# Column sums of the side products in a two-block layer kernel: ones matmuls read by VectorE instead of transposes copied by ScalarE

## The diff under test

`side_total` keeps its place and its wait. Instead of a transpose of each block it makes a matmul with the block as stationary operand and one column of ones as moving operand: the result is one column of 128 sums, and the 4 or 8 columns of a chunk lie side by side in one bank. `side_end` waits for TensorE and reads these columns from the bank. `side_columns` and its calls on ScalarE are gone, and with them the semaphore `side_col` and seven links a chunk. The tile `side_cols` stays in place under another name, so no other tile moves.

```diff
-'act_in0_conv': 7, 'act_in0_ret': 7,
+'act_in0_conv': 0, 'act_in0_ret': 0,
...
+        def side_totals(chunk):
+
+            return aux[side_bank[chunk] if isinstance(chunk, int) and chunk in only_x else 2]
...
-                        if k == 0 and (name == "in0_ret" or name == "in0_conv" and cs > 0):
-                            side_columns(side_first[name] // 8 + c - 1)
-                            if isinstance(c, int) and c == 7:
-                                side_columns(14)
...
-            def side_columns(chunk):
-
-                act.wait_ge(s["side_sum"], chunk + 2)
-                act.wait_ge(s["side_T"], chunk + 1)
-                vectors = 1 if isinstance(chunk, int) and chunk in only_x else 2
-                for v in range(vectors):
-                    bank = aux[side_bank[chunk]] if vectors == 1 else aux[2 + v]
-                    for j in range(4):
-                        ins = A(side_junk, bank[:, j * P:(j + 1) * P], ACT.Copy, accum_out=side_cols[:, v, j:j + 1])
-                        if (v, j) < (vectors - 1, 3):
-                            ch.link(ins)
-                ins.then_inc(s["side_col"], 1)
...
             def side_end(chunk):
 
-                dve.wait_ge(s["side_col"], chunk + 1)
+                dve.wait_ge(s["side_sum"], chunk + 2)
                 n = 1 if isinstance(chunk, int) and chunk in only_x else 2
-                V.tensor_tensor(out=sideT[:, 0:n, ds(4 * chunk, 4)], in0=side_cols[:, 0:n, :],
+                sums = side_totals(chunk)[:, 0:4 * n].rearrange("p (v j) -> p v j", v=n)
+                V.tensor_tensor(out=sideT[:, 0:n, ds(4 * chunk, 4)], in0=sums,
...
             def side_total(chunk):
 
                 pe.wait_ge(s["side_used"], 8 * chunk + 11)
-                for v in range(1 if isinstance(chunk, int) and chunk in only_x else 2):
-                    late = isinstance(chunk, int) and chunk in only_x
-                    bank, part = (aux[side_bank[chunk]], chunk % 2) if late else (aux[2 + v], v)
+                late = isinstance(chunk, int) and chunk in only_x
+                for v in range(1 if late else 2):
+                    part = chunk % 2 if late else v
                     for j in range(4):
-                        ins = tr(bank[:, j * P:(j + 1) * P], side_acc[:, part, j * P:(j + 1) * P])
+                        ins = mm(side_totals(chunk)[:, 4 * v + j:4 * v + j + 1], side_acc[:, part, j * P:(j + 1) * P], mat("ones")[:, 0:1], start=True, stop=True)
                 ins.then_inc(s["side_sum"], 1)
```

More of the change, by code:

```diff
@@ L63 @@
 BANK_AFTER = {24 + 8 * j + 2 * t: (j, t) for j in range(5) for t in range(4)}
-LINKS = {'pool_ret': 1, 'act_in0_conv': 7, 'act_in0_ret': 7, 'act_out0': 4, 'act_in1_conv': 0, 'act_in1_ret': 0, 'act_sb': 8, 'act_dil': 8, 'act_ffn_up': 0, 'act_gate': 0, 'dve_mod0': 0, 'dve_in0_conv': 11, 'dve_in0_ret': 14, 'dve_out0': 0, 'dve_mod1': 0, 'dve_in1_conv': 6, 'dve_in1_ret': 6, 'dve_sb': 8, 'dve_dil': 10, 'dve_ffn_up': 0, 'dve_gate': 2, 'pe_mod0': 0, 'pe_in0_conv': 0, 'pe_in0_ret': 0, 'pe_out0': 0, 'pe_mod1': 0, 'pe_in1_conv': 0, 'pe_in1_ret': 0, 'pe_sb': 0, 'pe_dil': 0, 'pe_ffn_up': 0, 'pe_gate': 0}
+LINKS = {'pool_ret': 1, 'act_in0_conv': 0, 'act_in0_ret': 0, 'act_out0': 4, 'act_in1_conv': 0, 'act_in1_ret': 0, 'act_sb': 8, 'act_dil': 8, 'act_ffn_up': 0, 'act_gate': 0, 'dve_mod0': 0, 'dve_in0_conv': 11, 'dve_in0_ret': 14, 'dve_out0': 0, 'dve_mod1': 0, 'dve_in1_conv': 6, 'dve_in1_ret': 6, 'dve_sb': 8, 'dve_dil': 10, 'dve_ffn_up': 0, 'dve_gate': 2, 'pe_mod0': 0, 'pe_in0_conv': 0, 'pe_in0_ret': 0, 'pe_out0': 0, 'pe_mod1': 0, 'pe_in1_conv': 0, 'pe_in1_ret': 0, 'pe_sb': 0, 'pe_dil': 0, 'pe_ffn_up': 0, 'pe_gate': 0}
 COLS, _n = {}, 0
@@ L218, in build @@
         side_acc = gates[:, 1, 0:1024].rearrange("p (v n) -> p v n", v=2)
-        side_junk = gates[:, 1, 1024:1024 + P]
-        side_cols = sb(layer, "side_cols", [P, 2, 4])
+        spare_cols = sb(layer, "spare_cols", [P, 2, 4])
         sideT = sb(layer, "sideT", [P, 2, 64])
@@ L311, in build @@
         free_a, free_d = sem("free_a"), sem("free_d")
-        for n in ("side_col half_a half_d side_used side_sum side_T loads_c loads_p loads_f act_chain dve_chain pool_chain "
+        for n in ("half_a half_d side_used side_sum side_T loads_c loads_p loads_f act_chain dve_chain pool_chain "
                   "consts lgx lgd cx cz csplit a_hi_split a_lo_split a_eaten sq_done sq_used x_scaled md_c md_T md_d mg_s mg_d mg_w mg_in mg1_in norm_sum norm_root norm_rstd xs_a xs_d tmp_a tmp_d "
@@ L1042, in out_step @@
                         mix_group(e, k)
-                phase(f"out{L}", lambda k: run_out_head(L, k, lambda j: ret(L, 7, j), lambda j: branch(j, L), lambda: side_columns(SIDE_CHUNKS - 1), lambda: None),
+                phase(f"out{L}", lambda k: run_out_head(L, k, lambda j: ret(L, 7, j), lambda j: branch(j, L), lambda: None, lambda: None),
                       lambda e, par, k: out_step(L, e, k))
```

## The program it belongs to

```python
shift, scale, gate = jnp.split(jax.nn.silu(c) @ w_mod + b_mod, 3, axis=-1)
hx = _rmsnorm(x, norm_w) * (1 + scale[:, None]) + shift[:, None]
a_h, a_b, a_c, a_z, q, k, v, r_z = _split_in(hx @ w_in)
...
x = x + gate[:, None] * (jnp.concatenate([y_conv, y_ret], axis=-1) @ w_out)
```

## The kernel as it stood

| | |
|---|---|
| median of 3 runs | 2915.84 us |
| the profiled execution: span, first to last instruction | 2914.5 us |
| TensorE busy | 98% |
| ScalarE busy | 46% |
| VectorE busy | 62% |
| mean granted TensorE clock | 0.997 |
| `in0_conv` and `in0_ret` with the side products | about 160 to 900 us of the span |

### One profiled run, no edit

The page is one execution under the profiler, slowest core; times in us unless marked ns, Lnnn a source line. Parts: engine busy times, 40 slices in busy tenths (PEclk is TensorE's granted clock), DMA queues, the critical chain, the costliest instruction groups (busy, mean ns, idle before and its releaser), DMA issues.

```text
span 2914.5 us, 41064 instructions
## 1 busy us (share of the span) xinstructions
PE 2865.1 (98%) x14517; PEld 2452.7 (84%) x14517; DVE 1806.0 (62%) x2333; ACT 1349.2 (46%) x1897; POOL 120.5 (4%) x130
## 2 busy tenths in 40 slices
PE   7999999999999999999999999999999999999999
PEld 4678888888888889998888899998888888888887
DVE  5878888878775346654446666665645554544465
ACT  6732222343443235434445567665544444434464
POOL 0000000010110000001111100000000000000000
PEclk9999999999999999999999999999999999999999
DMA  7855555445564326543334655556555555566655
GB/s 277 298 212 187 188 192 182 163 155 171 182 209 174 101 95 195 181 151 114 109 109 137 183 169 157 182 166 190 169 189 187 191 189 187 189 202 193 195 179 172
DMA packets 144778, 515.23 MB, mean 177 GB/s; under 512 B 16768, under 2 KB 16824, under 8 KB 142752
## 3 DMA queue, kind: packets, MB, share of 16 engines
q1 hardware_dynamic: 141264, 495.01, 52.2%
q0 software_dynamic: 3408, 18.77, 1.8%
HBM read 511.49 MB, written 2.22 MB: 176 GB/s over the span
## 4 chain that ended last, share of the span: by engine, by line
PE 90%; ACT 3%; DVE 3%; issue 2%; DMA 2%; POOL 0%; SPq 0%; ACTq 0%; DVEq 0%
PE main L1855 66%; PE main L1848 16%; PE aux L1805 2%; DMA raw<-in_w_mod 1%; PE aux L2010 1%; PE aux L2019 1%; ACT w_hi L630 1%; DVE w_lo L1121 1%; PE aux L2133 1%; PE aux L2096 1%; PE main L2115 1%; DVE gates L1187 0%; PE aux L2070 0%; ACT gates L668 0%; PE main L2233 0%
## 5 line engine op out<-in xcount | busy, mean ns | idle before, releaser
L1121 DVE TENSOR_TENSOR w_lo<-raw,w_hi 128x1024 fp32r<-128x1024 f32 (+1 forms) x836 | 1012.0, 1213 | 844.9 <-ACT w_hi L630 834.6
L630 ACT ACTIVATE w_hi<-raw 128x1024 fp32r<-128x1024 f32 (+1 forms) x836 | 859.0, 1031 | 1258.3 <-PE main L1855 938.7
L1855 PE MATMUL main<-w_hi,act_hi 128*128 128x512 f32 (+1 forms) x1408 | 531.1, 377 | 2.9 <-DVE scores L1366 1.5
L1855 PE MATMUL main<-w_hi,act_lo 128*128 128x512 f32 (+1 forms) x1408 | 522.0, 371 | 0.0
L1855 PE MATMUL main<-w_lo,act_hi 128*128 128x512 f32 (+1 forms) x1408 | 521.7, 371 | 0.0
L1855 PE MATMUL main<-w_hi,h_all 128*128 128x512 f32 x1664 | 519.7, 391 | 0.9 <-ACT pp L1089 0.9
L1855 PEld LDWEIGHTS main<-w_hi,h_all 128*128 128x128 f32 x1664 | 312.4, 188 | 65.7 <-DVE h_all L1314 1.3
L1855 PE MATMUL main<-w_hi,quarters 128*128 128x384 f32 (+1 forms) x1280 | 357.4, 351 | 0.0
L1855 PE MATMUL main<-w_lo,h_all 128*128 128x512 f32 x832 | 323.8, 389 | 0.0
L1848 PE MATMUL main<-act_hi,w_hi 128*128 128x256 f32 (+1 forms) x960 | 320.6, 334 | 2.1 <-DVE act_lo L1227 1.3
L1848 PE MATMUL main<-act_lo,w_hi 128*128 128x256 f32 (+1 forms) x960 | 319.2, 333 | 0.0
(11 more groups left out here) (299 smaller groups left out, 2702.9 us busy)
## 6 DMA issues: line engine op xcount, KB each, us to landing
raw<-in_w_ffn_up SPq DMA_DIRECT2D x176, 512.0 KB, 3.4
gates<-in_w_side SPq DMA_DIRECT2D x128, 512.0 KB, 3.6
raw<-in_w_in_ret SPq DMA_DIRECT2D x128, 512.0 KB, 4.2
raw<-in_w_in_conv SPq DMA_DIRECT2D x120, 512.0 KB, 4.1
raw<-in_w_out SPq DMA_DIRECT2D x96, 512.0 KB, 3.5
raw<-in_w_ffn_down SPq DMA_DIRECT2D x88, 512.0 KB, 4.2
raw<-in_w_mod SPq DMA_DIRECT2D x64, 512.0 KB, 4.5
raw<-in_w_sb SPq DMA_DIRECT2D x64, 384.0 KB, 3.2
```

Source lines behind the costliest of these rows:

```text
L630: A(w_hi[:, slot, 0:w], raw[:, slot, 0:w], ACT.Copy).then_inc(hi_split, 1)
L1121: V.tensor_tensor(out=w_lo[:, slot, 0:w], in0=raw[:, slot, 0:w], in1=w_hi[:, slot, 0:w].bitcast(F32), op=ALU.subtract).then_inc(lo_split, 1)
L1855: ins = mm(bank[:, c0:c1], x, w_part[:, slot, j * n + c0:j * n + c1], start=(k == 0 and j == 0 and i == 0), stop=(k == per - 1 and j == 1 ...
```

## Expected

The prediction took TensorE, busy 98% of the span, as the bound; +12.9 - 0.9 - 0.7 - 3.8 + 0.9 = +8.4 on the 2914.5 us span, plus 1.3 carried over, gave 2924.2 us. The range was 2912.5 to 2933.

## Measured

The kernel needs nearly the same time, 0.28% more.

The change takes 2924.37 us (median of 9 runs, 2921.84 to 2927.20), the kernel before 2916.32 us beside it on the same chip (9 runs). The ratio is 1.0028 with a 95% interval from 1.0019 to 1.0037: slower, by 8.05 us. The forecast was 2924.2 us and +8.4.

What follows compares the result with a forecast made beforehand.

Steps and rivals of the forecast that it cites:

- six chunks in `in0_conv`: TensorE already waits there for ScalarE's evacuation, so 0.15 us of each chunk's longer sums is covered: -0.9 us.
- start of `in0_ret`: Main matmul already waits for VectorE; sums of 1.79 us add 0.22 instead of 0.92: -0.7 us.
- chunk behind the wait: Side chunk at 528.01, ahead of which TensorE waits 2.53 us for side pieces; a half-clock stretch follows.
- five waits at the keys: TensorE at L2010: without ScalarE's copies the keys come some 4 us earlier, all five waits go, -3.8 us.
- The pass at 0.112: TensorE's sums: 224 passes at 0.112 us, priced from L2019, are 25.1 us against 12.2 for transposes, +12.9.
- (a): TensorE's sums: the load is short, a pass costs 0.067 us; -2.4 us, 2913.4, no change; 15%.
- (b): TensorE's sums: moving columns set the price, a pass costs about 0.01 us; -8.9 us, 2906.9; 8%.
- (e): TensorE's sums: the load is exposed, 0.19 us a pass; +26.7 us, 2942.5; 7%.
- The cover: Where TensorE stood anyway, longer sums are partly hidden: -0.9 us in `in0_conv`, -0.7 at the start of `in0_ret`.
- rival (c): TensorE's waits at the keys stay, the keys being late for another reason than the copies; +12.2 us, 2928.0; 7%.
- The clock: Half-clock stretch behind the wait at 528 may last once more as long: 0 to +1.7 us, taken as +0.9.
- Rival (d): Other chunks get half-clock stretches at 1.7 us each; half of 11 adds +9.4 us, 2933.6, all 2942.9; 8%.

Runs made afterwards that it cites:

- the one with reductions: Against the kernel before: transposes kept, ScalarE's copies removed, VectorE sums each bank by a reduction; 2912.97 us, once more 2911.69 us.
- one step later: Changed kernel with the matmul sums moved from step 0 to step 1 in chunks 1 to 5 of `in0_ret`; 2921.53 us.

## Afterwards

### Why the prediction was right

The sum holds term by term, but for the clock. The shift of the same TensorE instruction between the two traces gives the stage's cost: -1.37 us at its beginning (before 155.89, after 154.52; the stage ahead of it differs from run to run), +5.97 behind its last side chunk (899.14 and 905.11), 7.3 in all.

| term | forecast us | trace us |
|---|---|---|
| six chunks in `in0_conv` (0.92 less 0.15 of cover each) | +4.6 | +4.8 |
| start of `in0_ret` | +0.2 | +0.1 |
| chunk behind the wait, 0.92 and the clock's 0.9 | +1.8 | +1.0 |
| four chunks in `in0_ret` | +3.7 | +3.6 |
| four chunks with one vector | +1.8 | +1.7 |
| five waits at the keys | -3.8 | -3.7 |
| sum | +8.4 | +7.5 |

- **The pass at 0.112.** The decisive choice was L2019 as the nearest row, because it has the right load. 0.111 came out. One, 64 or 128 moving columns cost the same here; half the stationary columns cost 0.059. So rivals (a) and (b) fall by the load, and (e) by the period: with 0.111 us from start to start, a load of 192 ns is covered in part. The Trainium skill, "TensorE: Matmul & The Clock Gate", section "LDWEIGHTS (loading the stationary operand)", has the load go by the stationary columns; its formula gives an estimate of 107 ns for 128 and 53 for 64. The runs give 111 and 59 a pass, so as the price of a pass the rule holds and the formula is a little low; the load records themselves last 192 and 140 ns. The gap of some 25 ns for up to 64 moving columns, which the section "Back-to-back issue gap" of that page of the Trainium skill gives for a matmul taken by itself, shows only from the first pass of a row to the second (0.03 to 0.04 us in 14 of the change's 16 rows), and nowhere behind it.
- **The cover** in `in0_conv` and at the start of `in0_ret` was as read from the distances between starts.
- **The keys.** All five waits went. The relief on ScalarE was 3.9 us, not 4.7, since the split then waits for TensorE; it was still more than the longest wait. The prediction put all five down to the copies' time on ScalarE; that holds for four, while the fifth hung on ScalarE's stop for `sideT`, which went with the same calls. So the size of the term held, and one of its five parts had another path. The two kernels that have one part alone bear the sum out: sums by matmuls with copies +12.0 against a forecast of +12.2 (rival (c)), in part by luck, with four longer waits instead of five; no copies and no matmuls -2.2 and -2.6, with -3.7 in the stage's trace, within what a measurement of this kernel can tell.
- **The clock** is the term that was mis-sized: "between 0 and +1.7, I take +0.9". The stretch behind the wait was no longer than before, 3.4 us in both; it only moved from the transposes to the main matmuls behind the sums. From the first transpose or sum to the 40th main matmul behind it is 12.27 us before and 13.30 after, 1.0 more, of which the passes are 0.9: the clock's share was about +0.1. The lower bound was wrong too. One kernel, the one with reductions, had the stretch in one profile and not in the other, after the same wait:

```profile
528.90 1.09 PE L1797 MATMUL aux<-mats,gates 128*128 128x128 f32 x8 [2.53 <-DVE gates L1173]
529.75 0.48 PE L1847 MATMUL main<-w_hi,act_hi 128*128 128x512 f32 x1
...
200.00:907.00 707.00, 703.11 (x3281) 585.34 (x3280) 602.93 (x836) 208.42 (x233) 53.65 (x38) 1.00 0.49 178
```

  This is TensorE's timeline and a window of its second profile: 0.85 us for the transposes at full clock and 1.00 over the stage. So this term could be anything from -1.7 (no stretch) to +1.7 (6.7 us, as in two of the experiments), and the agreement of the total to 0.2 us is partly luck.
- **Rival (d)**, half clock at other chunks, did not occur at rows of sums of 1.7 us, in the profile of the change or of the three kernels with the same rows (64 columns, copies back, one step later): each has one stretch in the stage, near a wait. It did with rows of twice as many passes. That it was given a chance was right, but its evidence against, a wait of 1.20 us that left the clock alone, says little on it: in 11 of the 12 chunks with doubled sums the clock fell with no wait ahead.

### What to carry to other kernels

Price a 32-bit matmul with a tiny moving operand by its passes and its stationary columns, and look for a row with the same load, not one with the same moving columns: here 112 sums of one column cost twice as much as 112 transposes of 128. Where a copy off the path delays an engine's other work, remove it by giving its sum to an engine that has time, and leave the engine that bounds the kernel as it is. A term that hangs on the clock behind a single wait belongs in the range with both signs, since one profile is a single draw.

### What was not expected of the hardware

Rows of 32 one-column passes (some 3.5 us at full clock), with loads one after another in them, brought the granted clock to half in 12 of 12 chunks, for 3.4 or 6.8 us. The fall came 2.2 to 3.9 us after the first pass, in eight chunks while the row still ran; one of the 12 had the wait of 2.5 us ahead of it too. Rows of 16 passes (1.7 us) were without it wherever there was no wait of that kind near, also the four such rows of the chunks with one vector in the same trace. So a stream of such sums, with TensorE busy by the profile, ended as the wait did; a row of a length between the two was not tried. Where half clock caught a row, with doubled sums and with 64 columns, a pass took 0.213 us instead of 0.111, and its load record up to 0.34 us instead of 0.19: the load runs by this clock too. And the first pass with a half-width load started 0.09 us later than one with a full-width load, a delay whose cause these runs leave open.
